# Expert blocks of 32 tokens on four column tiles, and results added up in PSUM, in a mixture-of-experts layer

## The chip, the core and the metric

The kernel runs on one core of a Trainium2 chip. The metric is the device time of one execution in microseconds (us), the median of three runs. TensorE multiplies, VectorE (DVE), ScalarE (ACT) and GpSimd (POOL) do the rest, and SyncE (SP) issues most DMAs.

## What is computed

One layer of a diffusion backbone over 384 tokens of 1024 numbers: norm and modulation, one input projection, an RWKV-7 scan in both directions beside attention, an output projection, then experts: 4 of 32 for each token. The change lies in the experts. Cut to them, the reference is:

```python
logits = h @ w_router + b_router                     # 384 x 32
top_val, top_idx = lax.top_k(logits, 4)
gates = softmax(top_val)
# the tokens of each expert are put together in blocks
for each block xb of an expert e:
    glu, lin = split(xb @ w1[e] + b1[e])             # w1: 1024 x 2048
    glu = minimum(glu, 7); lin = clip(lin, -7, 7)
    act = glu * sigmoid(1.702 * glu) * (lin + 1)
    ys = act @ w2[e] + b2[e]                         # w2: 1024 x 1024
out[token] += gate * ys
x = x + g2 * out;  y = rmsnorm(x, norm_f)
```

All is fp32. An expert's weights are 12 MB (8 for `w1`, 4 for `w2`), and all 32 experts are read once. Over its own inputs the reference's router gives the experts, in the order of their numbers, 40 47 101 66 87 48 32 10 44 20 56 36 40 74 80 17 17 47 63 28 45 61 66 44 33 43 49 27 87 42 25 61 tokens.

## The kernel before

Each engine has its own program, written out by hand, and they meet at semaphores. Up to the second norm the work is the mixers'. Then the routing: the router's product, the four best, ranks of tokens within an expert, and lists that say which rows each block holds. VectorE does most of it with small steps, TensorE counts and turns with small products. In the end `list_all` multiplies one-hots (row in the block, block) and yields for every block the numbers of its rows; `tab` holds the order of the experts and where each one's blocks end.

The experts' weights come in chunks of 1 MB, 8 of `w1` and 4 of `w2` for each expert (`WC` = 12), into 18 places in SBUF (`NPLACE`). SyncE issues them in one order for all experts. A chunk's place is given out again when the last block of the expert that used it is through with it (`multiplied`, which counts the semaphore `mult`): the queue is thus at most 18 chunks ahead of the oldest that is still needed. Experts 0 and 1 come first, before the routing is known; the others follow in an order in which those with more than one block are spread out.

A block holds `HB` = 64 tokens of one expert. TensorE keeps the tokens' rows as weights of the array and lets the experts' weights stream through, 512 columns in an instruction. As 64 tokens fill half of the array's columns, two halves of the output columns run side by side, on two column tiles of 64 (`pair`). A block of `block_of` goes: biases, gate and linear products over the eight chunks (the first four chunks each alone, the rest as a group, `GROUPS`), the next block's rows turned by TensorE (`turn_rows`), the activation turned in two parts (`turn_act`), then the products with `w2`. VectorE and ScalarE compute the activation between. ScalarE copies the result out of PSUM and writes its rows to `rows_d` in DRAM, on its own DMA queue. GpSimd gathers the next block's rows of `h2_d` by the list, with an indirect DMA.

At the end GpSimd gathers, 12 times, one row of `rows_d` for each token; VectorE multiplies by the gates and adds up (`gathered`). The last block is left out of that: its result is added by a product with one-hots. Then come the gate `g2`, the residual, the final norm and three stores.

The order of experts gives 39 blocks of 64; when an expert has two, both use the same chunks, and the second gives the places back.

## Time and profile before

| | |
|---|---|
| runs | 1627.41, 1628.27, 1620.95 us; median 1627.41 |
| span of the profiled execution | 1626.1 us |
| TensorE busy | 1471.8 us, 91% |
| weight loads busy | 709.2 us, 44% |
| VectorE busy | 524.1 us, 32% |
| ScalarE busy | 262.0 us, 16% |
| GpSimd busy | 100.1 us, 6% |
| DMA | 510.78 MB, mean 314 GB/s |
| HBM | 491.03 MB read, 22.71 MB written |

The profile is of one execution; the spans of the instructions stand against its 1626.1 us. PE is TensorE, PEld its weight loads, DVE VectorE, ACT ScalarE, POOL GpSimd, SPq the DMA issues of SyncE. PEclk is the clock granted to TensorE as a share of 2.4 GHz. Products are pipelined, so that the duration of one says less than the distance from one to the next.

### The profile page before, as it was taken

The numbers are of one execution on the slowest core, as the hardware profiler recorded it, in microseconds if no ns is written. First come the engines' busy times: TensorE is split into PE (matmuls) and PEld (weight loads), VectorE is DVE, ScalarE is ACT, GpSimd is POOL, SyncE is SP. The second block draws the span as 40 slices with busy tenths as digits, with TensorE's granted clock in tenths as the row PEclk, the third lists the DMA queues.
The fourth block names the chain that finished last, engine by engine and source line by source line (L and its number), as shares of the span: only waits on it lengthen the run. The fifth ranks groups of instructions, "written<-read, shape, count | busy, mean of one in ns | idle before, by whom it ended". The sixth has DMA issues, their size and how long they took to land.

```text
span 1626.1 us, 26117 instructions
## 1 busy us (share of the span) xinstructions
PE 1471.8 (91%) x10008; PEld 709.2 (44%) x10009; DVE 524.1 (32%) x976; ACT 262.0 (16%) x514; POOL 100.1 (6%) x191
## 2 busy tenths in 40 slices
PE   4899998988997977999989999999999998998994
PEld 1677666767783452333323333333332332332331
DVE  2564544777777652101101101101011011110126
ACT  0332333221300210101101101101111010110110
POOL 1000000000001000000000000000000000000021
PEclk8899998999897977999999999999999999999996
DMA  9556835000016486999999999999999999999995
GB/s 363 201 191 238 324 133 187 2 9 3 2 55 218 148 353 278 420 421 421 422 421 421 422 421 421 422 421 422 422 420 422 421 421 421 420 422 422 421 406 189
DMA packets 97928, 510.78 MB, mean 314 GB/s; under 512 B 14752, under 2 KB 17072, under 8 KB 45160
## 3 DMA queue, kind: packets, MB, share of 16 engines
q1 hardware_dynamic: 82680, 480.08, 72.7%
q10 hardware_dynamic: 10336, 17.18, 2.8%
q0 software_dynamic: 4848, 12.59, 2.1%
q8 instruction: 50, 0.82, 0.2%
q14 instruction: 14, 0.11, 0.0%
HBM read 491.03 MB, written 22.71 MB: 316 GB/s over the span
## 4 chain that ended last, share of the span: by engine, by line
PE 64%; DMA 15%; DVE 10%; SPq 7%; issue 3%; ACT 1%; POOL 0%; DVEq 0%; ACTq 0%; POOLq 0%
PE bank L718 51%; PE bank L722 10%; SPq L595 6%; DMA ring<-w_moe_in 5%; DMA work<-w_moe_in 3%; DMA spare<-w_moe_in 3%; PE bank L725 3%; DVE work L2052 1%; DMA zbuf<-w_ada 1%; DMA work<-rows_d,dest 1%; DVE work L1781 1%; DVE work L1760 1%; DVE work L2053 1%; DVE work L1784 1%; ACT work L1235 1%
## 5 line engine op out<-in xcount | busy, mean ns | idle before, releaser
L718 PE MATMUL bank<-work 64*64 64x64 f32 (+3 forms) x5134 | 534.0, 355 | 39.0 <-DMA work<-w_moe_in 9.6
L718 PEld LDWEIGHTS bank<-work 64*64 64x64 f32 (+2 forms) x5134 | 246.4, 137 | 289.4 <-issue 235.8
L718 PE MATMUL bank<-ring,work 128*64 128x512 f32 (+1 forms) x1376 | 352.4, 606 | 17.0 <-DMA ring<-w_moe_in 10.9
L2046 DVE TENSOR_SCALAR work<-bank 128x512 f32<-128x512 f32 x39 | 27.0, 692 | 752.1 <-PE bank L718 752.1
L718 PEld LDWEIGHTS bank<-ring,work 128*64 128x64 f32 (+1 forms) x1376 | 115.4, 145 | 224.8 <-issue 192.8
L1235 ACT ACTIVATE work<-bank 128x512 f32<-128x512 f32 (+2 forms) x223 | 110.6, 513 | 561.5 <-PE bank L718 323.1
L722 PE MATMUL bank<-parts 128*128 128x512 f32 (+1 forms) x720 | 167.1, 386 | 3.0 <-DVE parts L448 3.0
L718 PE MATMUL bank<-zbuf,work 64*64 64x64 f32 (+2 forms) x966 | 139.1, 387 | 12.7 <-DMA zbuf<-w_moe_in 4.7
L722 PEld LDWEIGHTS bank<-parts 128*128 128x128 f32 x720 | 128.5, 190 | 33.6 <-issue 5.2
L1462 ACT ACTIVATE work<-work 128x512 f32<-128x512 f32 x39 | 24.6, 630 | 468.9 <-DVE work L2046 468.9
L718 PEld LDWEIGHTS bank<-zbuf,work 64*64 64x64 f32 (+2 forms) x966 | 65.2, 141 | 76.3 <-issue 58.5
L725 PE MATMUL bank<-ident,work 128*128 128x128 f32 (+1 forms) x340 | 67.1, 315 | 22.1 <-DVE work L2053 11.3
L448 DVE TENSOR_TENSOR parts<-ring,parts 128x1024 fp32r<-128x1024 f32 (+1 forms) x40 | 45.7, 1145 | 75.9 <-ACT parts L443 75.9
L725 PEld LDWEIGHTS bank<-ident,work 128*128 128x128 f32 (+1 forms) x340 | 47.5, 177 | 49.4 <-DVE work L2053 32.5
L718 PE MATMUL bank<-spare,work 128*64 128x512 f32 (+1 forms) x256 | 62.0, 563 | 3.2 <-ACT work L1235 2.2
L683 POOL TENSOR_TENSOR half<-half 128x1 f32<-128x1 f32 x38 | 7.0, 185 | 844.0 <-PE bank L725 831.1
L718 PE MATMUL bank<-first,work 128*64 128x512 f32 x208 | 53.0, 611 | 1.9 <-DMA first<-w_moe_in 1.9
L443 ACT ACTIVATE parts<-ring 128x1024 fp32r<-128x1024 f32 (+1 forms) x40 | 39.6, 994 | 76.7 <-PE bank L722 72.7
L2052 DVE TENSOR_SCALAR work<-bank 128x256 f32<-128x256 f32 x78 | 32.9, 421 | 55.3 <-PE bank L718 55.3
L670 POOL DMA_INDIRECT zbuf<-h_d,slots x39 | 41.0, 1052 | 19.8 <-issue 19.8
L718 PE MATMUL bank<-rowc 96*64 96x512 bf16 x234 | 39.9, 392 | 1.8 <-issue 1.8
L725 PEld LDWEIGHTS bank<-ident,zbuf 128*128 128x128 f32 x204 | 24.5, 153 | 37.8 <-issue 37.7
(264 smaller groups left out, 862.6 us busy)
## 6 DMA issues: line engine op xcount, KB each, us to landing
work<-w_moe_in SPq DMA_DIRECT2D x108, 1024.0 KB, 22.8
ring<-w_moe_in SPq DMA_DIRECT2D x84, 1024.0 KB, 25.6
work<-w_moe_out SPq DMA_DIRECT2D x64, 1024.0 KB
ring<-w_moe_out SPq DMA_DIRECT2D x44, 1024.0 KB, 22.1
ring<-w_ada SPq DMA_DIRECT2D x11, 2048.0 KB, 7.7
zbuf<-w_moe_in SPq DMA_DIRECT2D x22, 1024.0 KB, 26.7
first<-w_moe_in SPq DMA_DIRECT2D x21, 1024.0 KB
spare<-w_moe_in SPq DMA_DIRECT2D x21, 1024.0 KB
```

What stands on the lines that cost most here:

```text
L443: nc.scalar.activation(zpart(t, 0, n), z_quarter(t), ACT.Copy).then_inc(S["hi"], 1)
L448: eng.tensor_tensor(zpart(t, 1, n), z_quarter(t), zpart(t, 0, n), ALU.subtract)\
L595: sp.dma_start(place_of(turn_e, c), src).then_inc(s_place[(WC * turn_e + c) % NPLACE], 16)
L670: gp.indirect_dma_start(xg, None, h2_d.rearrange("t (h n) -> (t h) n", h=2), bass.IndirectOffsetOnAxis(ap=slots[:, 0:1], axis=0), bounds_c ...
L718: return pe.matmul(out, l, r, start=start, stop=stop)
L722: return pe.matmul(out, l, r, start=start, stop=stop, skip_group_check=True)
L725: return pe.transpose(out, src, ident[0:n, 0:n])
L1235: cp = lambda out, src, scale=1.0: sc.activation(out, src, ACT.Copy, scale=scale)
L1462: sc.activation(th, gl, ACT.Tanh, scale=ALPHA / 2).then_inc(S["thd"], 1)
L1760: tt(dst, bk(d, 2 * par + i).rearrange("p (c n) -> p c n", c=2), gramm[:, d:d + 1, :].broadcast_to([P, 2, 4 * HC]), M).then_inc(S["am"], 1)
L2046: ts(gl, B[0], LIMIT, None, ALU.min).then_inc(S["thd"], 1)
L2052: LL(ts(uu[:, seg], B[1][:, seg], LIMIT, -LIMIT, ALU.min, ALU.max))
```

## The change

A block holds 32 tokens. The output columns are split in four, on four column tiles of 32 (`fours`), 256 columns in an instruction. VectorE turns the rows and the activation in squares of 32 by 32 in SBUF, where TensorE turned them through PSUM; the columns of `h2` and the router's weights are laid out to suit, the latter in 16 small DMAs. The chunks are used in two groups of four. Results no longer go to DRAM: ScalarE copies a block's result to `ysb`, VectorE makes a one-hot with gates (`onto`, from `slot_of`, which the lists now carry beside the row numbers), and TensorE adds `onto` times `ysb` into six PSUM banks that hold the sums for all 384 tokens (`add_up`), on four row tiles of 32, in the middle of the next block. `add_up` runs once with zeros at the start, and once with the gates and the second biases (`turn_gates`). At the end VectorE takes the sums from PSUM, multiplies by `g2` and adds the residual. The buffer of DRAM rows, its zeros written early, and the 12 gathers are gone; the last expert is treated like the others.

```diff
--- before.py
+++ after.py
-HB = P // 2
+HB = P // 4
...
-GROUPS = [[c] for c in range(ALONE)] + [list(range(ALONE, W1C))]
+GROUPS = [list(range(ALONE)), list(range(ALONE, W1C))]
...
-        rows_d = dram("rows_d", (NBMAX * HB, D))
...
+        xT, actT = (at(work, 16384 + i * 256, KC, HB) for i in range(2))
+        gl, th, gg, uu, act = (at(work, 16896 + i * 256, 256) for i in range(5))
...
+        total = lambda q, j: B[1 + q][:, j * 256:(j + 1) * 256] if j < 2 else B[5 + q // 2][:, q % 2 * 256:(q % 2 + 1) * 256]
...
+            (wrout[c * HB:(c + 1) * HB, 2 * q:2 * q + 2, :],
+             a["w_router"].rearrange("o (h c q n) e -> n c q (o h) e", h=2, c=4, q=4)[:, c, q])
+            for c in range(4) for q in range(4)
...
-                if m == NZ + 1:
-                    sp.wait_ge(S["gpn"], 1)
-                    for r in range(NE * HB, NBMAX * HB, P):
-                        n = min(P, NBMAX * HB - r)
-                        sp.dma_start(rows_d[r:r + n, :], zeros[0:n, :]).then_inc(S["zfill"], 16)
...
+                gp.wait_ge(S["xtd"], it + 1)
+                gather_listed(it)
...
-            for n in range(NT * TOPK):
-                gp.indirect_dma_start(ygat[n], None, rows_d,
-                                      bass.IndirectOffsetOnAxis(ap=dest[:, n:n + 1], axis=0))\
-                  .then_inc(s_yg[n // TOPK], 16)
...
             def list_all():
-                pe.wait_ge(S["xtc"], 1)
+                pe.wait_ge(S["rowd"], 1)
                 pe.wait_ge(S["cmpd"], 2)
                 for n in range(NT * TOPK):
-                    for i in range(2):
-                        ins = mm(t1[:, 0:NBMAX], rowhot[:, n, :, :].rearrange("p h t -> p (h t)"), blkhot[:, i, n, :],
-                                 n == i == 0, n == NT * TOPK - 1 and i == 1)
+                    ins = mm(t1[:, 0:2 * NBMAX], rowhot[:, n, :, :].rearrange("p h t -> p (h t)"),
+                             blkhot[:, n, :, :].rearrange("p v b -> p (v b)"), n == 0, n == NT * TOPK - 1)
                 ins.then_inc(S["idxm"], 1)
...
+            def turn_gates():
+                pe.wait_ge(S["gated"], 1)
+                for j in range(NT):
+                    for q in range(4):
+                        ins = mm(B[0][q * NE:(q + 1) * NE, j * P:(j + 1) * P], dense[:, j, :], ident[:, :])
+                ins.then_inc(S["gated"], 1)
+
+            def add_up(l, r, n, start=False):
+                for s in range(NT):
+                    if s == 0 and not start:
+                        pe.wait_ge(S["accd"], 2 * n)
+                    elif s == 2:
+                        pe.wait_ge(S["accd"], 2 * n + 1)
+                    for q in range(4):
+                        j = (s - q % 2) % NT
+                        rows = slice(q * HB, (q + 1) * HB)
+                        ins = mm_part(total(q, j), l[rows, j * P:(j + 1) * P], r[rows, :], start, True)
+                    if s != 1:
+                        ins.then_inc(S["accd"], 1)
+
+            def fours(out, x, w, start, stop):
+                for q in range(4):
+                    ins = mm_part(out[q * HB:(q + 1) * HB, :], x, w(q), start, stop)
                 return ins
 
-            def bias(out, n):
-                for h in range(2):
-                    mm(out[h * HB:(h + 1) * HB, :], selw, b3[0:QMAX, n + h * CH:n + (h + 1) * CH], True, False)
-
-            def turn_act(it, i):
-                pe.wait_ge(S["actd"], 2 * it + (i + 1))
-                for k in (2 * i, 2 * i + 1):
-                    last = tr(t0[i][:, (k % 2) * P:(k % 2 + 1) * P], act[:, 2 * P * i + k % 2:2 * P * (i + 1):2])
-                last.then_inc(S["atm"], 1)
+            in_fours = lambda w, h: lambda q: w.rearrange("p (h c q n) -> p h c q n", h=2, c=4, q=4)[:, h, :, q, :]
...
+            pe.wait_ge(S["routeq"], 12)
+            add_up(iot, nothing, 0, True)
+            turn_gates()
             list_all()
...
+            def block_of(it, trio, turn_e):
+                pe.wait_ge(S["chos"], it + 1)
+                fours(gb, selw, in_fours(b3[0:QMAX, :], 0), True, False)
+                pe.wait_ge(S["xtd"], it + 1)
                 for group in GROUPS:
                     for c in group:
                         chunk_landed(trio, turn_e, c)
-                        ins = pair(gb, xT[:, c % 4, c // 4, :], place_of(turn_e, c)[:, 0:FF], c == W1C - 1)
+                        ins = fours(gb, xT[:, c, :], in_fours(place_of(turn_e, c), 0), False, c == W1C - 1)
                     if c == W1C - 1:
                         ins.then_inc(S["gmm"], 1)
+                    else:
+                        pe.wait_ge(S["yc"], it + 1)
+                        fours(lb, selw, in_fours(b3[0:QMAX, :], 1), True, False)
                     for c in group:
-                        pair(lb, xT[:, c % 4, c // 4, :], place_of(turn_e, c)[:, FF:2 * FF], c == W1C - 1).then_inc(S["mult"], 1)
-                if not last:
-                    pe.wait_ge(S["xgd"], 16 * it + 32)
-                    turn_rows()
-                else:
-                    pe.wait_ge(S["cmpd"], 3)
-                    for j in range(NT):
-                        ins = tr(B[3][:, j * P:(j + 1) * P], onto[:, j, :, :].rearrange("p h t -> p (h t)"))
-                    ins.then_inc(S["idxm"], 1)
-                pe.wait_ge(S["yc"], it + 1)
-                bias(yb, 2 * FF)
-                for i in range(2):
-                    turn_act(it, i)
+                        fours(lb, xT[:, c, :], in_fours(place_of(turn_e, c), 1), False, c == W1C - 1).then_inc(S["mult"], 1)
+                pe.wait_ge(S["ohd"], it + 1)
+                add_up(onto, ysb, it + 1)
+                pe.wait_ge(S["actd"], it + 1)
                 for c in range(W1C, WC):
-                    if c % 2 == 0:
-                        pe.wait_ge(S["atc"], 2 * it + ((c - W1C) // 2 + 1))
                     chunk_landed(trio, turn_e, c)
                     j = W2K[c - W1C]
-                    w = place_of(turn_e, c).rearrange("p (i n) -> p i n", i=2)
                     for i in range(2):
-                        ins = pair(yb, actT[:, 2 * (j % 2) + i, j // 2, :], w[:, i, :], c == WC - 1 and i == 1)
+                        w = place_of(turn_e, c).rearrange("p (i q n) -> p i q n", i=2, q=4)[:, i]
+                        ins = fours(yb, actT[:, 2 * j + i, :], lambda q: w[:, q, :], c == W1C and i == 0, c == WC - 1 and i == 1)
                     ins.then_inc(S["mult"], 1)
...
+            with pe.Fori(ended_by(NE - 2), ended_by(NE - 1)) as it:
+                block_of(it, 0, NE - 1)
+            pe.wait_ge(S["yc"], last_it + 2)
+            pe.wait_ge(S["ohd"], last_it + 2)
+            add_up(onto, ysb, last_it + 2)
...
                 sc.wait_ge(S["mult"], WC * it + (WC + ZQ_ALL))
-                sc.wait_ge(S["yo"], 32 * it + 32)
-                cp(ysb, B[2]).then_inc(S["yc"], 1)
-                sc.wait_ge(S["yc"], it + 2)
-                for h in range(2):
-                    dst = rows_q[bass.ds(it, 1), :, h * CH:(h + 1) * CH].rearrange("o t n -> t (o n)")
-                    sc.dma_start(dst, ysb[h * HB:(h + 1) * HB, :]).then_inc(S["yo"], 16)
...
+            tt(rowhot, iota[:, 0:HB].unsqueeze(1).unsqueeze(1).broadcast_to([P, NA, 4, HB]),
+               rmod.unsqueeze(2).unsqueeze(2).broadcast_to([P, NA, 4, HB]), ALU.is_equal).then_inc(S["rowd"], 1)
...
+                LL(ts(in_pairs(uu), in_columns(B[7][:, 0:256]), LIMIT, -LIMIT, ALU.min, ALU.max))
+                LL(stt(act, uu, 1.0, gg, A_, M))
+                ve.transpose(actT.rearrange("p c t -> p (c t)"), act).then_inc(S["actd"], 1)
+                if not last:
+                    ve.wait_ge(S["xgd"], 16 * it + 32)
+                    ve.transpose(xT.rearrange("p c t -> p (c t)"), xg).then_inc(S["xtd"], 1)
+                ve.wait_ge(S["accd"], 2 * it + 4)
+                ve.wait_ge(S["idxc"], 2)
+                ts(onto, iot, slot_of[:, bass.ds(it, 1)], slot_of[:, bass.ds(it + NBMAX, 1)], ALU.is_equal, M).then_inc(S["ohd"], 1)
...
             def summed(j):
-                ve.wait_ge(S["mult"], WC * last_it + (WC + ZQ_ALL + 1 + j))
-                first_half, second_half = (tt(facc[j][:, h * CH:(h + 1) * CH], own_bank[j][h], facc[j][:, h * CH:(h + 1) * CH], A_)
-                                           for h in range(2))
-                first_half.then_inc(S["chain"], 1)
-                chain[0] += 1
-                second_half.then_inc(S["summed"], 1)
+                g2 = g2b[min(j, 1)]
+                n = 256 if j < 2 else CH
+                for i in range(D // n):
+                    src = B[1 + i][:, j * n:(j + 1) * n] if j < 2 else B[5 + i]
+                    ins = tt(facc[j][:, i * n:(i + 1) * n], src, g2[:, i * n:(i + 1) * n], M)
+                    if i < D // n - 1:
+                        ins.then_inc(S["chain"], 1)
+                        chain[0] += 1
+                L(ins)
+                tt(facc[j], facc[j], x1[:, j, :], A_).then_inc(S["summed"], 1)
```

## Rows read from the trace of the kernel before

**Rows 1.** The page, 40 slices of 40.65 us: DMA busy in tenths, GB/s moved.

```profile
DMA  9556835000016486999999999999999999999995
GB/s 363 201 191 238 324 133 187 2 9 3 2 55 218 148 353 278 420 421 421 422 421 421 422 421 421 422 421 422 422 420 422 421 421 421 420 422 422 421 406 189
```

**Rows 2.** Table of stretches: us, each engine's busy us (instructions), PEclk, DMA share, GB/s.

```profile
610.00:615.00 5.00, 1.78 (x12) 1.27 (x12) 3.71 (x18) 0.74 (x2) 0.00 (x0) 0.50 0.02 6
615.00:620.00 5.00, 0.51 (x12) 0.54 (x13) 4.76 (x14) 0.00 (x0) 0.00 (x0) 0.50 0.00 0
...
700.00:1000.00 300.00, 285.59 (x1330) 98.59 (x1328) 35.96 (x72) 34.18 (x72) 18.62 (x48) 0.98 1.02 421
1000.00:1300.00 300.00, 287.60 (x1336) 99.34 (x1334) 35.95 (x72) 34.18 (x72) 18.62 (x48) 0.98 1.01 421
...
1590.00:1595.00 5.00, 2.75 (x8) 0.77 (x8) 0.00 (x0) 0.00 (x0) 0.00 (x0) 0.50 1.02 328
```

**Rows 3.** Chain of waits, in order of time: start us, us, what.

```profile
863.52 21.21 PE bank L718 x100
886.99 21.21 PE bank L718 x100
```

**Rows 4.** Timeline of the end: start us, us, engine, line, operation, count, [idle before].

```profile
1592.67 3.50 PE L718 MATMUL bank<-work 128*64 128x512 f32 x8 [2.25 <-DMA work<-w_moe_out]
...
1617.36 1.29 DVE L2072 TENSOR_TENSOR ring<-bank,ring 128x512 f32<-128x512 f32 x2
```

**Rows 5.** DMA queues (packets, MB, share), then issues with KB and us to landing.

```profile
q10 hardware_dynamic: 10336, 17.18, 2.8%
q0 software_dynamic: 4848, 12.59, 2.1%
...
rows_d<-work ACTq DMA_DIRECT2D x76, 128.0 KB, 6.9
...
y_sample<-ky SPq DMA_DIRECT2D x2, 512.0 KB, 2.7
...
zbuf<-h_d,slots POOLq DMA_INDIRECT x39, 6.9
```

**Rows 6.** Timeline of TensorE in the modulation, on four column tiles.

```profile
15.85 3.40 PE L718 MATMUL bank<-ring,condT 128*2 128x512 f32 x16 [1.28 <-DMA ring<-w_ada]
20.82 1.90 PE L718 MATMUL bank<-ring,condT 128*2 128x512 f32 x16 [1.58 <-DMA ring<-w_ada]
```

**Rows 7.** Groups by shape: count | busy us, mean ns of one | idle before.

```profile
L718 PE MATMUL bank<-work 64*64 64x64 f32 x2976 | 115.2, 222 | 15.9 <-DVE work L1784 8.5 <-DVE work L1799 5.6 <-issue 1.0
...
L1235 ACT ACTIVATE work<-bank 128x256 f32<-128x256 f32 x90 | 33.9, 384 | 103.3 <-PE bank L718 71.8 <-PE bank L725 27.9 <-issue 3.6
...
L2052 DVE TENSOR_SCALAR work<-bank 128x256 f32<-128x256 f32 x78 | 32.9, 421 | 55.3 <-PE bank L718 55.3
...
L1784 DVE STREAM_TRANSPOSE work<-work 128x512 f32<-128x512 f32 x24 | 17.1, 712 | 0.8
...
L718 PE MATMUL bank<-spare 64*128 64x512 f32 x24 | 11.0, 1063 | 2.2 <-DVE ky L1832 0.8 <-DVE states L1704 0.7 <-ACT work L1235 0.7
```

**Rows 8.** Timeline inside the expert stage: weight loads, and GpSimd's steps of a gather.

```profile
986.78 0.14 PEld L718 LDWEIGHTS bank<-ring,work 128*64 128x64 f32 x2 [0.29 <-issue]
...
1008.41 0.18 POOL L683 TENSOR_TENSOR half<-half 128x1 f32<-128x1 f32 x1 [21.34 <-PE bank L725]
...
1009.50 1.05 POOL L670 DMA_INDIRECT zbuf<-h_d,slots  x1 [0.50 <-issue]
```

**Rows 9.** Timeline of the routing's end and the first expert block.

```profile
617.52 1.82 DVE L2017 TENSOR_TENSOR work<-zbuf 128x768 bf16<-128x768 f32 x2
...
619.49 1.28 PE L718 MATMUL bank<-work 128*128 128x55 bf16 x24 [6.58 <-DVE work L2017]
...
622.52 1.06 PE L718 MATMUL bank<-rowc 96*64 96x512 bf16 x4 [1.76 <-issue]
...
626.85 2.04 SPq L595 DMA_DIRECT2D ring<-w_moe_in  x2
```

289 lines of the change are left out of this document (110 added, 179 removed).

## The prediction

> **What bounds the kernel now.** I read the forty slices first. From slice 17 to slice 38 the DMA engines are at nine tenths or more and move 420 to 422 GB/s (406 in slice 39), which no other stage holds [rows 1]. That is the expert stage: 32 experts of 12 MB each. The table of stretches gives 421 GB/s at a DMA share of 1.01 to 1.02 between 700 and 1300 us, with TensorE busy too, but not the limit [rows 2]. The chain of waits says how close the two are: one block of 64 tokens follows the next after 886.99 - 863.52 = 23.47 us [rows 3], and 39 blocks make 915 us, against 384 chunks of 1.0486 MB at 421 GB/s (2.49 us each), 956 us. So the stream of weights sets the time, and TensorE has 4% to spare. Both ends matter: from 610 to 620 us the stream stands still (6 and 0 GB/s), because its places are full or held back while the routing runs [rows 2], and its last chunk lands at about 1592.6 us, where TensorE stops waiting for it [rows 4]; 33.5 us of tail follow.
>
> So I don't ask what TensorE saves. I follow the stream: when it resumes, what it carries, where it stands still, and what follows its last chunk.
>
> **The number of blocks.** Run over its own inputs the reference gives the experts 10 to 101 tokens, 1536 in all. In blocks of 64 that is 39 (the x39 gathers [rows 5]): 25 experts with one, 7 with two. In blocks of 32 it is 64: 8 experts with one block, 17 with two, 6 with three (66 to 87 tokens), one with four (101). The first two in order (40 and 47 tokens) and the last (61) go from one block to two. The order of the experts stays, for the seven that are spread out are the same seven.
>
> **One block on TensorE, T.** It has 96 products of 256 columns, each of two instructions (a product in fp32 is recorded as two; 48 products made the 96 instructions of a block before). On two column tiles 512 columns took 21.21 us per 100 [rows 3], 0.212 each. Do four column tiles run at once? Sixteen instructions of 512 columns on four tiles took 1.90 us, 119 ns each, and 3.40 us in a spell before, where the clock was slower [rows 6]: yes, a quarter each. With 256 columns that is 53 ns, and 192 x 53 = 10.24 us. Issue doesn't forbid it: 64x64 instructions came every 115.2 us / 2976 = 39 ns [rows 7]. Eight bias products of one pass add 0.21.
> Then the adding-up: 12 products, 24 instructions, on four row tiles of 32. No row shows four row tiles. Two tiles of 64 rows had products of 1063 ns in flight at 11.0 us / 24 = 458 ns apart [rows 7], so two overlap. From four overlapped to none that is 24 x 53 = 1.3 to 24 x 213 = 5.1 us. I take 1.9: four overlapped, as column tiles do, and 0.6 for changing the tiling twice. It stands where TensorE would otherwise wait for VectorE: two steps of 0.42 and a transpose of half the 0.71 us kind, some 0.44 [rows 7], with signals 1.5 us. That wait is covered, and is the price of the place if the adding-up is faster. With 0.3 for the loop's turn T = 12.7 us; bounds 12.0 and 15.9.
> The TensorEngine Tiling (Array Packing) page of the Trainium skill, section Key Properties, says that changing the tiling mode drains the engine; a block now changes twice. No row here isolates such a change.
> Off TensorE: the gather of a block's rows starts when those before are transposed. GpSimd needs 1009.50 - 1008.41 = 1.1 us until it issues [rows 8], the rows land 6.9 us on [rows 5], VectorE transposes for 0.44: with signals about 8.6 us, less than T. VectorE's wait for the rows holds the one-hot and the next block's gate behind it, so it counts only above T. ScalarE's copy of the result (0.38 [rows 7]) hides behind the next block's first four chunks (1.8 us); without that cover it would cost some 0.6 a block.
>
> **What the stream carries.** Gone are 76 writes of 128 KB [rows 5], 10 MB; the gathers still fetch 6.3 MB, in pieces of 1 KB instead of 2. Before, each chunk came with 16.5 / 384 MB of the rest, 4.1%: 2.49 x 1.041 = 2.60 us. After, 1.6% if bytes count, twice that if pieces do: 2.53 to 2.57. The gather queue's 4848 packets took 2.1% of the engines for 12.59 MB, ScalarE's 10336 took 2.8% for 17.18 [rows 5]: bytes mostly, so 2.54. Over the 366 chunks after the first 18 this saves 22 us. The final gather of 12 x 512 KB also goes; it held up the last chunk (366 x 2.60 from 628.9 would end at 1580.5, and it landed at 1592.6 [rows 4]): 12 us. The zero rows no longer written early and the router's weights loaded in 16 parts lie beside TensorE's work of that stage: 0, at most 3 us gained.
>
> **When it resumes.** Before, the lists took TensorE 1.28 us from 619.49, the first block began at 622.52, and at 626.85 the first place of expert 0 was free [rows 9]; data flowed at 628.9. After, VectorE's work ahead of the lists is about as long: the row one-hots have as many elements, 1536, and the block one-hots 828 more at 1.82 / 1536 us an element [rows 9], 1 us, while two reductions move into a wait. The list products become 24 instructions in fp32 of 156 columns: 3.1 to 6.2 us at the two clocks. The first adding-up and the turned gates lie in front of them, in TensorE's wait for VectorE; without row overlap they add 6. With ScalarE's second copy the first block starts at 626 to 636; I take 628. Expert 0 now has two blocks, and a place is freed in the last: after four gate chunks, the bias and one linear chunk, T + 2.36 us from the start. From a free place to flowing data I take 2.0 us (512 KB out took 2.7 [rows 5], of which 1.25 is the data, and issue and signals add some). So the stream resumes at 628 + 12.7 + 2.36 + 2.0 = 645.1, 16 us later.
>
> **Where it stands still.** 18 places are a look-ahead of 6 chunks, 15.24 us. TensorE ends a first block 1.2 us behind the last chunk; the last of n blocks starts (n - 2) T later, and its first freed place gives data 4.36 on. The stream idles 1.2 + (n - 2) T + 4.36 - 15.24 = (n - 2) T - 9.7 us: nothing at two blocks, 3.0 at three, 15.7 at four. Six times 3.0 and 15.7 make 33.7. Before, no expert had more than two, and the rate held throughout [rows 1].
>
> **The sum.** Last chunk: 645.1 + 366 x 2.54 (929.6) + 33.7 = 1608.4. The last expert's first block ends 1.2 later, its second 12.7 on: 1622.3. Then the copy (0.5), the last adding-up (2.1) and VectorE: for 128 tokens four products out of PSUM at 0.42 and an addition of 1.2, 8.85 us for all three. From the third sum to the end were 1626.1 - 1618.65 = 7.5 us [rows 4], the same steps as after. Tail 19.0: 1641.3. The span shown is 1626.1, the runs' median 1627.41; the 1.3 us around it stay: **1643 us**. Against before: resume +16, stalls +34, bytes -22, final gather -12, tail -1 (its row sums gone, one block more).
>
> **Rivals.**
> (1) *The stream keeps up* (not slower). If the adding-up vanishes in VectorE's wait (T 12.0), the gathers run where the stream stands still (a chunk 2.50) and the first block starts at 626, it resumes at 642.4, idles 14.5 + 6 x 2.6 and ends at 1587.5; with 1.2 + 12.0 + 18.5 + 1.3 that is 1620. Each us of T is worth ten (start 1, expert of four 2, six of three, last 1), so it decides at T = 12 with a chunk of 2.50. For it: column tiles do overlap fully; against: every wait at the block's edge has to vanish.
> (2) *TensorE becomes the bound.* Without overlap of the row tiles T is 15.9, two blocks outlast 12 chunks (31.8 against 30.5), and the same sum gives 1675, with 1.3 for each of 17 experts some 1697. A halved clock in stretches acts alike: it was 0.50 between 1590 and 1595, after waits [rows 2, 4], and a first block at the stream's pace leaves TensorE idle two thirds of the time; 3 us more for each expert of three or four is 1664. Against: 0.98 in the stage [rows 2].
> (3) *The gather is late.* Landing after 11 us instead of 6.9, its loop sets T; after 14, T is 15.7 and the time about 1690. Against: fewer bytes in a gather.
> (4) *Weight loads show.* Two loads took 0.14 us and were hidden in 0.43 us of products [rows 8]. Exposed, half the columns at half of 70 ns, they add 192 x 0.035 = 6.7: T 19.4, and 628 + 64 T + 20 is about 1890. Against: 21.21 us per 100 [rows 3] leaves no room for a load.
> TensorE: Matmul & The Clock Gate in the Trainium skill, section Measured speedup vs the span model, says that a load overlaps products only of another row group; column tiles share theirs. By that rule rival 4 holds. The trace disagrees, in 64-column tiles.
>
> **How the numbers follow.** The forecast, with T 12.2 to 13.6, chunk 2.52 to 2.565 and start 626 to 631, spans 1628 to 1664: 0.53, of which 0.15 lie under 1635.5. Rival 1: 0.20 (0.11 faster, 0.09 same), rival 2: 0.19, rival 3: 0.05, rival 4: 0.03. A difference under 0.5% (8 us) can't be told from none here. Faster 0.11, same 0.24, slower 0.65. The range 1615 to 1690 leaves out the lower third of rival 1, half of rivals 2 and 3 and rival 4.
>
> **What would show it.** A block period near 12.7 us where blocks follow without waiting (T wrong above 13.6 or under 12); DMA near zero from 627 to 645, a dip of 16 us at the four-block expert and of 3 us at the six; 421 GB/s between; the last chunk near 1608 with a whole block behind it; gathers landing under 9 us. A stage without dips, or a first place free before 640, would make me wrong towards faster; a period above 15.2 us with TensorE over 95% busy, towards slower.

## The result: 1645 us, 1.2% slower

The changed kernel takes 1644.67 us (median of four runs), the kernel before 1626.09 (four as well): a ratio of 1.0123, with a 95% interval of 1.0099 to 1.0147. The profiled execution has a span of 1641.8 us, where the forecast's sum gave 1641.3. TensorE's busy time fell from 1471.8 to 1397.7 us and the bytes written to HBM from 22.7 to 6.7 MB, and the end came later all the same.

The page of the changed kernel, forty slices of 41.05 us: DMA busy in tenths, GB/s moved (compare [rows 1]).

```profile
DMA  9556544000007566996999999999999999999992
GB/s 364 195 199 226 173 148 169 2 9 3 24 33 245 209 256 268 418 420 246 422 420 386 421 420 403 386 421 420 370 420 420 372 420 419 383 419 421 386 420 122
```

Before, the row held 420 to 422 from slice 17 to slice 38. Now it reaches 421 again, but dips to 246 once and to 370 to 403 at every third slice or so: the stream of weights stands still seven times. And it resumes later at the start of the stage. Stretches of 5 us of the changed kernel: each engine's busy us (instructions), granted clock, DMA share, GB/s.

```profile
625.00:630.00 5.00, 5.00 (x96) 3.04 (x91) 1.38 (x3) 0.42 (x1) 0.00 (x0) 1.00 0.00 2
630.00:635.00 5.00, 4.84 (x96) 2.99 (x92) 1.83 (x5) 0.23 (x2) 1.55 (x4) 1.00 0.07 17
635.00:640.00 5.00, 5.00 (x104) 3.02 (x96) 0.00 (x0) 0.38 (x1) 0.00 (x0) 1.00 0.28 99
640.00:645.00 5.00, 4.83 (x88) 2.88 (x84) 3.21 (x7) 0.65 (x2) 0.50 (x3) 1.00 1.00 421
...
765.00:770.00 5.00, 4.96 (x89) 2.88 (x80) 2.46 (x6) 0.64 (x2) 0.00 (x0) 1.00 0.00 0
770.00:775.00 5.00, 4.87 (x92) 3.00 (x96) 0.77 (x3) 0.38 (x1) 1.54 (x4) 1.00 0.03 8
775.00:780.00 5.00, 5.00 (x100) 3.06 (x96) 0.63 (x1) 0.07 (x1) 0.00 (x0) 1.00 0.54 157
780.00:785.00 5.00, 4.84 (x90) 2.83 (x84) 2.59 (x6) 0.57 (x2) 1.29 (x4) 1.00 1.02 429
```

TensorE is busy all through both gaps and the DMA engines are not: 0.00 to 0.28 of them until 640, 0.00 to 0.54 at the expert with four blocks. By the kernel's order all 18 places then hold weights that a further block still needs.

The block itself, in the chain of waits of the changed kernel (start us, us, what; compare [rows 3]):

```profile
1148.07 10.84 PE bank L713 x200
...
1158.93 0.62 DVE work L2007
...
1159.58 0.44 DVE work L2008
...
1160.04 0.46 DVE work L2009
...
1160.54 3.66 PE bank L713 x64
1164.20 0.38 issue
1164.58 7.39 PE bank L713 x136
```

From 1148.07 to 1160.54 a block takes 12.47 us inside an expert: 10.84 of products and 1.63 in which VectorE clamps, multiplies and transposes. At an expert's edge 0.38 for the loop is added. The adding-up is not in the chain; its 1.58 us run inside the 1.63.

The end, in the timeline (start us, us, engine, line, operation, count, [idle before]; compare [rows 4]):

```profile
1610.81 1.07 PE L713 MATMUL bank<-work 128*32 128x256 f32 x16 [1.38 <-DMA work<-w_moe_out]
...
1620.68 3.66 PE L713 MATMUL bank<-work 128*32 128x256 f32 x64 [0.16 <-DVE work L2009]
1624.41 0.38 ACT L1219 ACTIVATE rowc<-bank 128x256 f32<-128x256 f32 x1 [5.98 <-PE bank L713]
1624.92 1.58 PE L713 MATMUL bank<-rowc 32*128 32x256 f32 x24 [0.58 <-ACT rowc L1219]
1626.57 1.42 DVE L2028 TENSOR_TENSOR ring<-bank,work 128x256 f32<-128x256 f32 x4 [5.34 <-PE bank L713]
```

The last chunk lands at 1610.8 (TensorE's last wait for weights), a whole block follows it to 1624.34, then the copy, the adding-up and VectorE's sums: 31.0 us to the end.

### A common scale for the runs

One number varies between executions, mostly for a reason that no kernel here contains: when the expert stage begins. In the profiles the first expert block starts at 622.5 in the kernel before, at 620.6 in the changed kernel, and between 615.0 and 626.8 in the kernels below. Of kernels with the same code up to there, the changed one begins at 620.57 and the kernel e9 at 623.91; the kernel before at 622.52 and e6 at 614.99. One place where this arises is the stretch from 400 to 425 us. First the changed kernel:

```profile
400.00:425.00 25.00, 22.14 (x574) 19.68 (x571) 16.66 (x33) 6.36 (x17) 0.00 (x0) 1.00 0.02 4
```

Then e9:

```profile
400.00:425.00 25.00, 22.27 (x507) 20.08 (x499) 13.95 (x29) 4.99 (x14) 0.00 (x0) 0.81 0.01 4
```

The granted clock is 1.00 of full speed in one and 0.81 in the other, so part of the stretch ran at the lower of the two levels, with TensorE about as busy (22.1 and 22.3 of 25 us); VectorE and ScalarE get less done in it. The kernel before had 0.87 there, e6 1.00. The other place is the router's products, between 580 and 600 us: groups of sixteen take 1.97 us in one profile and up to 3.62 in another. All three groups take 1.97 in e6, one of three does in the kernel before, two in the changed kernel, one in e9. So each profile is read from the start of the first block, in this table; all times are us. "Given back" is SyncE's issue of the first chunk into a freed place. "Standing still" is the idle share of the DMA engines at the experts of three and four blocks, added up from the times of their packets in the trace, in steps of half a microsecond. It depends a little on which steps are taken in: all that are busy to less than 0.9 give 39.2 us for the changed kernel instead of 37.3, and move the differences between kernels by less than 1 us. e10 and e11 begin the first block ahead of the list, so that they have no start to compare.

| kernel | median | ratio to before (95%) | start | given back | standing still | last chunk | span | start to end |
|---|---|---|---|---|---|---|---|---|
| before | 1626.1 | 1 | 622.5 | 626.9 | 0 | 1592.7 | 1626.1 | 1003.6 |
| after | 1644.7 | 1.0123 (1.0099-1.0147) | 620.6 | 637.4 | 37.3 | 1610.8 | 1641.8 | 1021.2 |
| e1 longer block | 1663.0 | 1.0238 (1.0205-1.0272) | 624.3 | 644.2 | 46.3 | 1628.3 | 1660.2 | 1035.9 |
| e2 one row tile | 1646.7 | 1.0150 (1.0125-1.0175) | 620.9 | 637.5 | 34.6 | 1607.0 | 1637.9 | 1017.0 |
| e3 two blocks at most | 1609.2 | 0.9918 (0.9891-0.9945) | 624.8 | 642.9 | 0 | 1575.2 | 1606.2 | 981.4 |
| e4 first expert one block | 1637.3 | 1.0076 (1.0046-1.0106) | 623.7 | 628.1 | 40.3 | 1606.1 | 1637.0 | 1013.3 |
| e5 chunks alone | 1635.4 | 1.0054 (1.0038-1.0070) | 624.2 | 639.8 | 28.7 | 1605.4 | 1636.5 | 1012.3 |
| e6 before, no row writes | 1599.4 | 0.9858 (0.9829-0.9886) | 615.0 | 619.5 | 0 | - | 1596.6 | 981.6 |
| e7 last expert one block | 1638.7 | 1.0068 (1.0044-1.0092) | 626.8 | 643.6 | 37.0 | 1617.3 | 1638.0 | 1011.2 |
| e8 e5 and e7 | 1626.1 | 1.0004 (0.9985-1.0023) | 625.1 | 640.8 | 28.6 | 1604.9 | 1623.3 | 998.2 |
| e9 two products | 1644.5 | 1.0121 (1.0096-1.0147) | 623.9 | 640.7 | 42.7 | 1619.9 | 1650.6 | 1026.7 |
| e10 first block early | 1623.4 | 0.9986 (0.9967-1.0005) | - | 639.7 | 27.9 | 1604.2 | 1622.7 | - |
| e11 the same, sums zeroed | 1618.5 | 0.9964 (0.9942-0.9987) | - | 633.1 | 28.6 | 1599.1 | 1617.6 | - |

Where the 17.6 us between before and after lie (1021.2 - 1003.6): from the start to the first place given back 16.8 against 4.3, +12.5; from there to the last chunk 973.4 against 965.8, +7.6, which is 37.3 of standing still less 29.7 of shorter transfers; from the last chunk to the end 31.0 against 33.4, -2.5.

### The profile page after: what moved, and what is told of

Same layout as the page of the kernel before. It is cut to its first block, busy times and chain, and to the rows that moved or that the text cites. A ratio compares the mean times of both kernels' runs of the same rounds, so it can differ in the third digit from the quotient of the medians.

```text
span 1641.8 us, 47276 instructions
## 1 busy us (share of the span) xinstructions
PE 1397.7 (85%) x20097; PEld 864.8 (53%) x20098; DVE 594.8 (36%) x1172; ACT 214.3 (13%) x474; POOL 127.5 (8%) x280
## 4 chain that ended last, share of the span: by engine, by line
PE 25%; DMA 25%; SPq 7%; DVE 3%; issue 2%; DVEq 0%; POOL 0%; ACT 0%
PE bank L713 25%; DMA work<-w_moe_out 9%; DMA zbuf<-w_moe_out 8%; SPq L592 7%; DMA ring<-w_moe_out 6%; DVE work L2007 1%; DMA work<-w_moe_in 1%; DMA ring<-w_moe_in 1%; DVE work L2009 1%; DVE work L2008 1%; DVE ring L2028 0%; PE bank L709 0%; DVE ring L2033 0%; SPq L595 0%; DVEq L160 0%
## 5 line engine op out<-in xcount | busy, mean ns | idle before, releaser
L713 PE MATMUL bank<-work 128*32 128x256 f32 x5504 | 353.6, 395 | 46.3 <-DMA work<-w_moe_in 28.7
L713 PE MATMUL bank<-ring,work 128*32 128x256 f32 x3968 | 264.1, 396 | 43.9 <-DMA ring<-w_moe_in 25.8
L713 PEld LDWEIGHTS bank<-work 128*32 128x32 f32 x5504 | 175.3, 113 | 193.4 <-DMA work<-w_moe_in 44.3
L713 PEld LDWEIGHTS bank<-ring,work 128*32 128x32 f32 x3968 | 126.2, 113 | 146.8 <-DMA ring<-w_moe_in 35.7
L709 PE MATMUL bank<-work 64*64 64x64 f32 (+3 forms) x3448 | 152.7, 234 | 17.9 <-DVE work L1744 8.5
L713 PE MATMUL bank<-rowc 32*128 32x256 f32 (+1 forms) x2072 | 144.2, 371 | 21.9 <-issue 21.3
L709 PEld LDWEIGHTS bank<-work 64*64 64x64 f32 (+2 forms) x3448 | 128.8, 137 | 36.4 <-issue 14.9
L713 PEld LDWEIGHTS bank<-rowc 32*128 32x128 f32 (+1 forms) x2072 | 88.2, 166 | 81.4 <-issue 68.6
L713 PE MATMUL bank<-zbuf,work 128*32 128x256 f32 x1408 | 96.9, 401 | 13.3 <-DMA zbuf<-w_moe_out 11.9
L1219 ACT ACTIVATE work<-bank 128x512 f32<-128x512 f32 (+2 forms) x68 | 34.7, 564 | 191.9 <-PE bank L716 99.7
```

The costliest lines, as they stand in the source:

```text
L709: return pe.matmul(out, l, r, start=start, stop=stop)
L713: return pe.matmul(out, l, r, start=start, stop=stop, skip_group_check=True)
L1219: cp = lambda out, src, scale=1.0: sc.activation(out, src, ACT.Copy, scale=scale)
```

## The experiments

The theory: the stream sets the time, and a block's length counts only where the stream has no free place or has ended. The rivals: TensorE bounds the stage, so all 64 blocks count; the adding-up is a cost of its own; the bytes saved are worth nothing or everything.

### e1: a longer block

```
-                fours(gb, selw, in_fours(b3[0:QMAX, :], 0), True, False)
+                for _ in range(9):
+                    fours(gb, selw, in_fours(b3[0:QMAX, :], 0), True, False)
```

> The changed kernel with its first bias product issued nine times instead of once at the head of every block (the eight extra ones overwrite the same bank, nothing else changes). Eight times 0.21 us makes each block about 1.7 us longer on TensorE (period inside an expert 12.5 to 14.2 us). Theory (the stream of weights sets the time; a block counts only where the stream stands and behind the last chunk, eleven block lengths: two ahead of the first freed place, eight over the seven experts of three and four blocks, one at the end): 11 x 1.7 = +18 us, about 1663 us. Rival 1 (TensorE bounds the stage, all 64 blocks count): +107 us, about 1750 us. Rival 2 (the time is lost to the added bytes or to the routing, the block is hidden): 0 to +3 us.

Measured: 1663.0 us, +18.3 on the medians. The chain of waits of e1:

```profile
1159.17 11.71 PE bank L713 x232
...
1170.91 0.62 DVE work L2008
...
1172.52 2.56 PE bank L713 x41
```

The 32 extra instructions take 11.71 - 10.84 = 0.87 us, 27 ns each, and not 1.7: an instruction of a bf16 product lasts half as long as one of the two that an fp32 product is recorded as. So the theory should have said 11 x 0.87 = 10 us. From start to end the run is 14.7 longer: 3.1 ahead of the first place (the first of the two blocks there ran in part at the lower clock, granted 0.58 from 624 to 632 us), 9.0 in standing still, 0.9 behind the last chunk, the rest in the transfers. The other 3.7 of the span's 18.4 are a later start. The full +18 agrees with the expectation by accident; what stands is that 64 x 0.87 = 56 us were put into the blocks and some 15 came out. TensorE is not the bound, and the block is not hidden either.

### e2 and e9: less adding-up

e2:

```
-                    for q in range(4):
+                    for q in range(4 if start else 1):
                         j = (s - q % 2) % NT
```

> The changed kernel with the adding-up of each block cut to one of its four row tiles (three products instead of twelve; left out of the computation: three quarters of the columns of the experts' sum). Theory (the adding-up runs while TensorE waits for VectorE's clamp, product and transpose anyway): the period of a block keeps 12.5 us to 0.3 us, the stage gains nothing but the shorter last adding-up, 0 to -4 us, about 1642 us. Rival (the adding-up or the change of tiling is a cost of its own in each block): the period falls by 1.1 us or more, 11 x 1.1 = -12 us; where TensorE bounds the stage, -70 us.

Measured: 1646.7 us, no gain. The timeline of e2 shows why this says little of the cost:

```profile
1615.19 1.56 PE L713 MATMUL bank<-rowc 32*128 32x256 f32 x6
```

Six instructions of one row tile take 1.56 us (260 ns each), the 24 of all four took 1.58 (66 ns each). The four row tiles run side by side, so three quarters of the products can go and no time goes with them. e9 keeps two products of the twelve:

```
                         rows = slice(q * HB, (q + 1) * HB)
-                        ins = mm_part(total(q, j), l[rows, j * P:(j + 1) * P], r[rows, :], start, True)
+                        if start or s == q == 0 or (s, q) == (2, 0):
+                            ins = mm_part(total(q, j), l[rows, j * P:(j + 1) * P], r[rows, :], start, True)
```

> The changed kernel with the adding-up of a block cut to two of its twelve products, both of one row tile (left out of the computation: the other ten). A third of the run with one row tile of four, whose six instructions took as long (1.57 us) as the twenty-four of all four tiles (1.62 us), so that run had not taken the time away. Here four instructions stand, about 1.0 us. Theory (the adding-up lies inside the 1.6 us that VectorE needs anyway): the period of a block inside an expert stays 12.5 us, the end comes 0.5 us sooner behind the last block, about 1644 us. Rival (the adding-up is a cost in each block): the period falls by 0.5 us, 11 x 0.5 = -6 us, or -35 us where all blocks count.

Measured: 1644.5 us, and in the chain of waits

```profile
1154.28 10.84 PE bank L713 x200
...
1165.14 0.61 DVE work L2008
...
1166.74 3.66 PE bank L713 x64
```

a period of 12.46 us against 12.47. But in the blocks too the four instructions that are left took 1.45 us where 24 took 1.58, not the 1.0 that was expected, so neither run takes the adding-up's time away. That it does not set the period is read from the wait behind it: TensorE stands 0.16 us after the adding-up until VectorE's transpose is through, 0.28 in e9. The adding-up is free by that much; a longer one would show. Its last turn gained next to nothing: two pairs of instructions with a wait between them took 1.44 us. (The profile of e9 starts late and stands still 42.7 us; the medians of both kernels agree.)

### e3: no expert with more than two blocks

```
             L(cp(rkm, B[7][:, 0:NT * NE].rearrange("p (j e) -> p j e", j=NT)))
+            L(ts(ohr[:, 0:NT, :], rkm, 2.0 * HB - 0.5, 1000.0 * HB, ALU.is_gt, M))
+            L(tt(rkm, rkm, ohr[:, 0:NT, :], A_))
...
             L(ve.tensor_reduce(nbc, over, X, A_))
+            L(ts(nbc, nbc, 2.0, None, ALU.min))
```

> The changed kernel with at most two blocks for an expert (left out: tokens of an expert past its 64th, so the third blocks of six experts and the third and fourth of one, eight of 64 blocks). Theory (the DMA engines stand still 37.6 us at these seven experts, and nowhere else between 640 and 1610 us): these standstills go, -38 us, and 1 MB less is gathered, -2.6 us: about 1604 us. Rival 1 (TensorE bounds the stage): -8 x 12.5 = -100 us. Rival 2 (the standstills are made up for by faster transfers afterwards, or the bytes alone set the time): -3 us.

Measured: 1609.2 us, -35.5. Stretches of e3:

```profile
700.00:1000.00 300.00, 237.14 (x3708) 125.00 (x3704) 54.12 (x118) 17.11 (x50) 26.60 (x68) 0.89 1.01 420
1000.00:1300.00 300.00, 234.94 (x3774) 123.28 (x3764) 54.68 (x119) 17.15 (x50) 26.40 (x68) 0.92 1.01 420
```

420 GB/s throughout, although TensorE's granted clock is only 0.89 and 0.92. From the first place given back to the end the run takes 963.3 us against 1004.4: -41.1, where 37.6 of standing still and 2.6 of bytes were expected to go. On the span 5.5 of that are lost to a later start (4.2) and a slower first block (1.3). Eight blocks less would have been 100 us if TensorE were the bound.

### e4: one block for the first expert

```
+            L(ts(ohr[:, 0:NT, 0:1], rkm[:, :, 0:1], 1.0 * HB - 0.5, 1000.0 * HB, ALU.is_gt, M))
+            L(tt(rkm[:, :, 0:1], rkm[:, :, 0:1], ohr[:, 0:NT, 0:1], A_))
...
+            L(ts(nbc[0:1, :], nbc[0:1, :], 1.0, None, ALU.min))
```

> The changed kernel with one block for the first expert instead of two (left out: its tokens past the 32nd). Theory (the stream stands still from the eighteenth chunk until the first expert's last block gives its first place back, so it resumes one block earlier, at 627 instead of 639 us): -12.5 us, about 1632 us. Rival (the late resume is made up for, because TensorE is behind or the places run out at the second expert anyway): 0 to -4 us.

Measured: 1637.3 us, -7.3. SyncE's issues of chunks into `ring` after 600 us in e4 (duration min/median/max, first and last start):

```profile
L592 SPq DMA_DIRECT2D ring<-w_moe_in x6: 116/334/881, 628.1 to 638.8; - x6
```

The first place is given back 4.4 us after the start of the first block instead of 16.8: the 12.4 us are there. 3.0 of them are lost again to longer standing still and 1.6 to slower transfers, and the start was 3.2 later in this profile. The medians do not exclude the expected -12.5: the two ratios lie 0.0047 apart, -12.5 us would be 0.0077, and each ratio is known to 0.0024 or 0.0030. The longer standing still is mostly one expert's, 5.8 us where the changed kernel had 3.6 (steps under 0.9); the granted clock of the 18 us ahead was 0.81 there against 1.00 (more on this below).

### e5: the first place earlier

```
-GROUPS = [list(range(ALONE)), list(range(ALONE, W1C))]
+GROUPS = [[c] for c in range(ALONE)] + [list(range(ALONE, W1C))]
...
-                    else:
+                    elif group[0] == 0:
                         pe.wait_ge(S["yc"], it + 1)
```

> The changed kernel with one part of the change undone: the first four chunks of a block are each multiplied for both halves before the next, as in the kernel before, so that the first place is given back after one chunk and not after four. Theory (each standstill of the stream ends with the first place given back): three chunks of one half are 3 x 8 products of 56 ns = 1.3 us, saved at eight standstills (the start and the seven experts of three and four blocks): -10 us, about 1634 us. Rival (the stream is not held by that place, or the wait for the row copy that now comes earlier lengthens every block): 0 to +4 us.

Measured: 1635.4 us, -9.2 on the medians (ratios 1.0123 to 1.0054). Start to first place 15.6 against 16.8, standing still 28.7 against 37.3: -9.8 together. This part of the change, small in the diff, carries half of the loss: the order of the eight groups of products of four chunks sets when a place comes free, and at eight standstills that is the time.

### e6: what the row writes cost before

```
-                sc.wait_ge(S["yc"], it + 2)
-                for h in range(2):
-                    dst = rows_q[bass.ds(it, 1), :, h * CH:(h + 1) * CH].rearrange("o t n -> t (o n)")
-                    sc.dma_start(dst, ysb[h * HB:(h + 1) * HB, :]).then_inc(S["yo"], 16)
```

> The kernel before without the writes of its result rows to DRAM in the loop over blocks (left out: 10 MB of rows; the final gathers read as many bytes of another tensor, so their cost stays). Theory (bytes beside the stream cost the stream their time, so that the change saved some 22 us by them): -22 us, about 1603 us. Rival (they are hidden in gaps of the stream, or on other queues): 0 to -4 us.

The lines shown are those of the writes; the final gathers read as many bytes of another tensor, and the waits on the writes go too. Measured: 1599.4 us, -27.0 (the ratio says -1.4 +- 0.3%), and from start to end 981.6 against 1003.6: -22.0. That is the -22 expected: the bytes cost the stream their full time. The rest of the median's difference is within the spread of the start (615.0 against 622.5). The saving that the change makes is real, and it is spent elsewhere.

### e7, e8: a one-block expert at the end

```
+            L(stt(single, nbc, 1.5, first_two, ALU.is_lt, ALU.is_gt))
...
+                mm(B[5][0:NE, 8:9], crank[0:NE, 0:NE], single)
+                mm(B[5][0:NE, 9:10], crank[0:NE, P:P + NE], single)
...
             L(tt(key, key, base, A_))
+            L(cp(ones, B[5][0:NE, 8:10]))
+            L(stt(ones[:, 0:1], ones[:, 0:1], 1.0, ones[:, 1:2], A_, ALU.is_equal))
+            L(stt(key, ones[:, 0:1], single, key, M, A_))
```

> The changed kernel with one more rule in the order of the experts: the last of the experts that have one block goes to the end of the order (three small VectorE steps and two products more in the routing). Theory (behind the last chunk a whole block of the last expert's two stands): with one block there the time after the last chunk falls from 31 to 18.5 us, -12 us, about 1633 us. Rival (the stream ends as much later, or the routing's steps delay the start by as much): 0 to -3 us.

> The changed kernel with both of these: chunks taken alone and a one-block expert at the end. Theory: -22 us, about 1623 us, that is level with the kernel before or 0.1 to 0.3 per cent under it. Rivals as for the two: where either gives nothing, 1632 us or more.

Measured: e7 1638.7 us (-6.0; -10.0 from start to end), e8 1626.1 (-18.5). The edit also costs something ahead of the start, where this scale does not see it: from the router's product to the list pass 19.1 us in both, 17.6 in the changed kernel. So 1.5 of each gain is given back there, a part of what the rival said. The end of e7:

```profile
1617.29 1.94 PE L714 MATMUL bank<-work 128*32 128x256 f32 x16 [1.39 <-DMA work<-w_moe_out]
...
1619.79 2.94 PE L714 MATMUL bank<-rowc 32*128 32x256 f32 x24 [0.57 <-ACT rowc L1222]
```

Now TensorE waits for each of the last chunks, and after these waits the adding-up took 2.94 us instead of 1.58, and the last chunk's products 1.94 instead of 1.07: the lower clock (granted 0.52 from 1617 to 1624 us). So 20.7 us follow the last chunk in e7, and 18.5 in e8, where the same steps ran at full clock (1.00 from 1605 to 1612 us; 31.0 before the edit). In e8 the two parts add up: 998.2 from start to end against 1021.2, -23.0, or -21.5 with the 1.5 us in the routing, where -22 was expected; the medians give -18.5.

### e10, e11: the first block ahead of the list

```
+            def first_block():
+                pe.wait_ge(S["chos"], 1)
+                pe.wait_ge(S["ohd"], 1)
+                fours(gb, selw, in_fours(b3[0:QMAX, :], 0), True, False)
+                pe.wait_ge(S["xtd"], 1)
+                for c in range(W1C):
+                    chunk_landed(0, 0, c)
+                    ins = fours(gb, xT[:, c, :], in_fours(place_of(0, c), 0), False, c == W1C - 1)
+                ins.then_inc(S["gmm"], 1)
+                list_all()
+                no_sums((3, 4, 5), 1)
...
             place_experts()
+            turn_gates()
+            no_sums((1, 2, 6), 1)
             pe.wait_ge(S["routeq"], 12)
-            add_up(iot, nothing, 0, True)
-            turn_gates()
-            list_all()
```

> The kernel with chunks taken alone and a one-block expert at the end, and a third part: the first block's products of the first half run before the list of all rows is made, while TensorE would wait for VectorE; the gates are turned before the last tables; the sums are not set to zero by products of their own, the first block's products overwrite instead. Theory (the stream resumes when the second block of the first expert gives its first place back, so what the first block does earlier counts in full): the eight chunks' products (3.6 us) and the register loads between the list and the first block (about 2.5 of 3.4 us) leave the path, -6 us against the kernel with the other two parts, about 1620 us, 0.3 to 0.5 per cent under the kernel before. Rival (the second block's rows arrive later than the block begins, or the transpose that now stands ahead of VectorE's tables costs as much): 0 to -2 us.

> The changed kernel with three parts: chunks taken alone; a one-block expert at the end; the first block's products of the first half before the list of all rows, with the gates turned before the last tables, the six banks of sums set to zero by one product each (three ahead of the tables, three while ScalarE copies the list), and the register with the last block's number loaded at the end. The run before it differs in the sums alone (it overwrote them in the first block, so that parts of that block's sums were left out) and gave its first place back 5.7 us sooner after the routing's first products than the kernel with two parts. Theory: -6 to -7 us against the kernel with two parts (1626 us), about 1620 us, 0.3 to 0.4 per cent under the kernel before. Rival (what the first block gains is given back later, as the standstill at the third expert grows by it): 0 to -3 us, level with the kernel before.

The diff is that of e11. e10 has no products for the zero sums and lets the first block's products overwrite the banks instead; parts of that block's sums are left out by it. They differ in one thing more: e10 still loads the register with the last block's number ahead of its first block, and e11 at the end.

Measured: e10 1623.4 us, -2.7 against e8, where -6 was expected and its rival had 0 to -2; e11 1618.5 us, -7.7. By the intervals of the ratios each of the two differences is uncertain by 4 to 5 us. The profiles say more: from the router's product to the first place given back pass 42.2 us in e8, 36.6 in e10 and 34.8 in e11. In e10 the first products stand behind 2.60 us of register loads and run in part at the lower clock (granted 0.64 from 619 to 624 us), so that the list comes 21.2 us behind the router's product, where e8 has 19.1 and e11 19.4. The timeline of TensorE in e11:

```profile
611.47 1.46 PE L714 MATMUL bank<-zbuf 128*128 128x512 bf16 x3
612.93 0.41 PE L714 MATMUL bank<-rowc 96*32 96x256 bf16 x4
613.28 1.17 PE L714 MATMUL bank<-ring,work 128*32 128x256 f32 x16
614.28 2.76 PE L714 MATMUL bank<-work 128*32 128x256 f32 x48
617.82 3.42 PE L710 MATMUL bank<-work 128*128 128x156 f32 x24 [0.78 <-DVE work L2019]
621.08 0.81 PE L714 MATMUL bank<-zbuf 128*128 128x512 bf16 x3
621.85 0.29 PE L714 MATMUL bank<-rowc 96*32 96x256 bf16 x4
```

From the list's end to the first block there were 3.40 us of issue and then 3.6 us of products; now 0.8 lies there and the products ran while VectorE made its tables. The first place is given back 633.1 - 617.8 = 15.3 us after the list's products begin; in e8 it was 640.8 - 617.7 = 23.1, so -7.8 (-7.5 from the router's product), where -6 to -7 was expected. Standing still did not grow (28.6 in both). The ratio to the kernel before is 0.9964, interval 0.9942 to 0.9987: this version is faster than the changed kernel, and than the one before by 0.4%, clear of its interval but under the 0.5% that the prediction called the least that can be told.

## Why the prediction was right, and where its steps were off

The time (1645 for 1643) and the direction came from the right mechanism: the stream carries less, resumes later, stands still at seven experts and ends a block ahead of TensorE. e3, e5, e6 and e8 took one or two of these away and got about their price, e4 two thirds of it. Of the single terms some were off, and they cancelled: the stream resumed 6.1 us earlier than forecast (639 against 645.1), stood still 3.6 longer, took 4.9 more for its chunks and had 1.9 less behind the last one, +0.5 together. That the sum met the span within 1 us is luck; the mechanism is not. One of the signs that were to mean "faster" did come, a first place free before 640 (637.4), and the time was not faster, because of these other terms.

- **T.** 12.7 was forecast and 12.47 measured, by another composition. The products are 10.84 as forecast (10.45) within 0.4. The adding-up was put at 1.9 with 0.6 for changes of tiling, and VectorE's 1.5 called the price of the place "if the adding-up is faster". It is faster, 1.58, so VectorE's chain is the term: 1.63. The margin is the 0.16 us that TensorE waits behind the adding-up. The 0.6 for changes of tiling does not show as a term of its own, and no run isolates such a change.
- **The start, 628 against 620.57.** The timeline of the changed kernel's TensorE there (compare [rows 9]):

```profile
613.28 3.88 PE L709 MATMUL bank<-work 128*128 128x156 f32 x24 [0.17 <-DVE work L1984]
620.57 0.29 PE L713 MATMUL bank<-rowc 96*32 96x256 bf16 x4 [3.40 <-issue]
620.69 1.63 PE L713 MATMUL bank<-ring,work 128*32 128x256 f32 x16
```

  The change's own part was near: list products and the gap behind them are 3.88 + 3.40 = 7.3 us against 1.28 + 1.76 = 3.0, and the routing ahead of the list took 17.6 us from the router's product instead of 17.0: +4.9 together, where the sum had 628 - 622.5 = 5.5. The rest lies ahead of the router's product, which stands at 595.6 us here and at 602.5 in the profile that the sum was built on. 3.9 of these 6.9 us arise between 410 and 432 us, where both kernels take the same steps, at a granted clock of 1.00 here and 0.77 there. How much of the rest is the change's is open, for e6, with the code of the kernel before up to there, has its router's product at 595.0. A forecast from one profile takes over its luck; with the same code the starts here differ by 3.3 us (after and e9) and by 7.5 (before and e6).
- **From the start to the first place, 15.1 against 16.8.** The first block's products are slower at first: sixteen instructions took 1.63 us, later 1.05. The granted clock was 0.66 from 620 to 625 us and 1.00 behind that; TensorE had only waited for the 3.40 us before.
- **Standing still, 33.7 against 37.3.** The four-block expert cost 15.8 (15.7 forecast), the six others 2.7 to 4.7 each, 21.5 together, where 18 was forecast. In the four other profiles with the same blocks (e2, e4, e7, e9) the sum is 34.6 to 42.7. What the forecast's sum left out is the granted clock of this stage: 0.91 from 700 to 1300 us, where TensorE is busy 253 of 300 us, against 0.98 with 286 to 288 busy before [rows 2]. Its rival 2 had this, at 3 us more for each expert of three or four. Here are the 18 us ahead of two standstills of the changed kernel, the end of the expert's first block and most of its second:

```profile
881.00:899.00 18.00, 17.09 (x316) 10.08 (x312) 4.13 (x10) 1.41 (x4) 3.10 (x8) 1.00 1.01 419
...
1005.50:1023.50 18.00, 15.26 (x248) 8.09 (x242) 3.23 (x7) 1.03 (x3) 1.90 (x7) 0.91 1.01 420
```

  The first is followed by 3.1 us of standing still, the second by 4.8 (steps under 0.9). In the second TensorE had waited 1.15 and 1.42 us for the expert's last chunks, and then sixteen instructions took 1.93 us instead of 1.07. So it goes at all 30 standstills of experts of three blocks in the profiles of the changed kernel, e2, e4, e7 and e9: 2.6 to 3.6 us behind a granted clock of 1.00 (16 times), 4.0 to 5.1 behind 0.91 (12 times), 5.8 and 5.9 behind 0.81. The forecast's 3.0 holds at full clock. That the clock adds the rest is read from these rows; no run set the clock.
- **A chunk, 2.54 against 2.55** ((1610.8 - 639 - 37.3) / 366). Over 366 chunks that is the 4.9 us. The row writes' 22 is confirmed by e6. As the transfers shrank by 29.7 us and not by the 34 forecast, some 8 are left for the final gather and the rest where 12 was forecast; no run took the gather away. (By its own factors the forecast's chunk before is 2.59 us and not 2.60, which would split the 34 into 19 and 15; the sum does not use it.)
- **Behind the last chunk, 32.9 against 31.0.** VectorE's sums took 7.8 us (1626.57 to 1634.35) where 8.85 was put, which its own terms make 8.6: four products of 256 columns took 1.42 together, not four times 0.42. The last adding-up and its copy took 2.2 instead of 2.6, and the block 13.5 instead of 13.9.

Of the rivals: TensorE as the bound would have made e1 56 us slower and e3 100 us faster, and neither happened. "The stream keeps up" needed T at 12.0 and no waits at the edge; with four instructions of adding-up left VectorE's chain still keeps T at 12.46 (e9), and the edges add 0.38. The gathers landed after 6.2 us (median, at most 7.1), well inside T.

Rival 4, the weight loads, is decided by the period: 200 instructions in 10.84 us are 54 ns each, and the page's row of loads is

```profile
L713 PEld LDWEIGHTS bank<-work 128*32 128x32 f32 x5504 | 175.3, 113 | 193.4 <-DMA work<-w_moe_in 44.3
```

113 ns for a load, twice the time from one instruction to the next: loads overlap products of the other column tiles, and each other. The Trainium skill (TensorE: Matmul & The Clock Gate, section The mechanism, which stands just ahead of the one that the prediction names) says in its list of what overlaps that a load overlaps products only where the row group differs. These tiles share their row group, and the trace disagrees with that rule for them.

## What to carry to other kernels

Where a stream with few places sets the time, ask of each edit when it gives the first place back and what still stands behind the last transfer, not what it saves on an engine. Making units of work smaller multiplies the passes that hold a place: 64 short blocks instead of 39 long ones cost 12.5 us at the start and 37 at seven experts, more than 30 us of saved transfers. Such a loss is got back cheaply at those points: an order of eight groups of products (9 us on the medians), a one-block expert at the end of the order (6 in e7, 9 on top of e5) and work moved into the wait ahead of the first block (8).

## What the runs showed of the hardware

- Four row tiles of 32 rows run side by side: 24 instructions in 1.58 us, six instructions of a single tile in 1.56.
- An instruction of 256 bf16 columns on four column tiles takes 27 ns; each of the two of an fp32 product takes 55 (10.84 us less eight times 27 ns, over 192).
- VectorE's two clamps of 128x256 out of PSUM take 623 and 607 ns where the same shape took 421 [rows 7]. The changed clamps read every second column and write halves; that the stride is the cause is argued, no run took it away.
- The granted clock of a stage can differ between executions of the same code (0.81 and 1.00 from 400 to 425 us; e9 falls back by 3.8 us against the changed kernel between 409 and 429), and the start of a later stage moves with it, more than half of some effects measured here.
- Inside the expert stage a standstill of the stream was 4.0 to 5.1 us long where the granted clock of the 18 us ahead was 0.91, and 2.6 to 3.6 where it was 1.00 (28 cases at experts of three blocks).
